# Places and semaphores of a gather ring: expected-free placement, and one semaphore count per four V rows

## The diff under test

A list made when the program is built gives each gather the place whose expected end is earliest. The expected end of a U row is nine gathers after its own, that of a V row thirteen gathers after the last of its quad. The order of the gathers and their number stay. The semaphores of landing no longer belong to places: U gathers count on 14 in turn, and the four gathers of a quad count on one of four. TensorE therefore has one wait ahead of a quad where it had four.

```diff
+QUADS_IN_RING = 4
...
+U_STAY, V_STAY = 9, 13
+
+def places(order):
+    row = {n: key for key, n in order.items()}
+    free, last, out = [0] * RING, [None] * RING, []
+    for n in range(len(row)):
+        kind, k = row[n]
+        at = min(range(RING), key=lambda i: (free[i], i))
+        out.append((at, last[at]))
+        end = n + U_STAY if kind == "u" else order["v", QUAD * (k // QUAD) + QUAD - 1] + V_STAY
+        free[at], last[at] = end, n
+    return out
...
-        landed = [sem(f"landed{i}") for i in range(RING)]
+        u_landed = [sem(f"u_landed{i}") for i in range(RING)]
+        quad_landed = [sem(f"quad_landed{i}") for i in range(QUADS_IN_RING)]
...
-        def await_tile(eng, kind, n):
-            at = order[kind, n]
-            eng.wait_ge(landed[at % RING], 16 * (at // RING + 1))
-            return ring[:, at % RING, :]
+        place_of = places(order)
+        def await_u(eng, n):
+            eng.wait_ge(u_landed[n % RING], 16 * (n // RING + 1))
+            return ring[:, place_of[order["u", n]][0], :]
+        def await_quad(eng, n):
+            eng.wait_ge(quad_landed[n % QUADS_IN_RING], 16 * QUAD * (n // QUADS_IN_RING + 1))
+            return [ring[:, place_of[order["v", QUAD * n + i]][0], :] for i in range(QUAD)]
...
-            def gather(at, table, idx):
-                if at >= RING:
-                    kind, n = gathers[at - RING]
+            def gather(at, table, idx, landed):
+                at, before = place_of[at]
+                if before is not None:
+                    kind, n = gathers[before]
                     if kind == "u":
                         pool.wait_ge(dots_done, n + 1)
                     else:
                         pool.wait_ge(summed, n // QUAD + 1)
-                pool.indirect_dma_start(ring[:, at % RING, :], None, table,
-                                        ...).then_inc(landed[at % RING], 16)
+                pool.indirect_dma_start(ring[:, at, :], None, table,
+                                        ...).then_inc(landed, 16)
...
-                tiles = [await_tile(pe, "v", v_before(v) + QUAD * q + i) for i in range(QUAD)]
+                tiles = await_quad(pe, quads_before(v) + q)
```

More of the change, by code:

```diff
@@ L677, in gather @@
                         pool.wait_ge(summed, n // QUAD + 1)
-                pool.indirect_dma_start(ring[:, at % RING, :], None, table,
-                                        bass.IndirectOffsetOnAxis(ap=idx, axis=0)).then_inc(landed[at % RING], 16)
+                pool.indirect_dma_start(ring[:, at, :], None, table,
+                                        bass.IndirectOffsetOnAxis(ap=idx, axis=0)).then_inc(landed, 16)
             def item(kind, b, k):
@@ L690, in item @@
                             pool.wait_ge(sample_packed, 48)
-                    gather(order["u", n], u_table, u_idx[:, i, k:k + 1])
+                    gather(order["u", n], u_table, u_idx[:, i, k:k + 1], u_landed[n % RING])
                 elif kind == "v":
@@ L695, in item @@
                         pool.wait_ge(expertT_ready, b + 1)
-                    gather(order["v", n], v_table, v_idx[:, i, t:t + 1])
+                    gather(order["v", n], v_table, v_idx[:, i, t:t + 1], quad_landed[n // QUAD % QUADS_IN_RING])
             th = Threader(item)
@@ L948, in dot @@
                         dve.wait_ge(weight_ready, u)
-                row = await_tile(dve, "u", n)
+                row = await_u(dve, n)
                 ch.put(v_.tensor_tensor_reduce(out=row, in0=row, in1=ux_ps, scale=1.0, scalar=0.0,
```

## What the kernel has to compute

```python
def block(xblk):                      # 128 tokens
    q = (xblk @ w_q).reshape(PEER_BLOCK, PEER_HEADS, 2, PEER_HALF)
    s = jnp.einsum('thcd,hcnd->thcn', q, sub_keys)
    sv, si = lax.top_k(s, PEER_TOPK)
    ...
    top_s, pos = lax.top_k(cand, PEER_TOPK)
    expert = jnp.take_along_axis(cidx, pos, axis=-1)
    g = jax.nn.softmax(top_s, axis=-1)
    u = u_table[expert]
    hid = jax.nn.gelu(jnp.einsum('thkd,td->thk', u, xblk), approximate=False)
    v = v_table[expert]
    return jnp.einsum('thk,thkd->td', g * hid, v)
```

## The kernel as it stood

| what | before |
|---|---|
| median of three runs | 3616.26 us |
| profiled execution, its own time | 3620.96 us |
| its span | 3619.0 us |
| PE busy | 1946.4 us (54%) |
| DVE busy | 2034.9 us (56%) |
| POOL busy | 2098.1 us (58%) |
| bytes moved by DMA | 1285.93 MB, 355 GB/s |
| of these the gathers' queue (q0) | 1140.99 MB, 82.4% of 16 engines' span |
| U gathers, V gathers | 1088 and 1088, 954 and 973 ns each on POOL |

### Profiler output for the unedited kernel

How to read it: one execution, slowest core, us unless ns; L and a number is a source line. 1 busy time by engine, 2 the same in 40 slices (tenths; PEclk the granted TensorE clock), 3 DMA queues, 4 the chain that set the end, 5 groups by cost and what they waited for, 6 DMA issues and landing times. The chain is left out here.

```text
span 3619.0 us, 24344 instructions
## 1 busy us (share of the span) xinstructions
PE 1946.4 (54%) x7864; PEld 779.5 (22%) x7864; DVE 2034.9 (56%) x4553; ACT 311.9 (9%) x706; POOL 2098.1 (58%) x2183
## 2 busy tenths in 40 slices
PE   6875744864763457457634366567534323323446
PEld 4444311333320112233201022222201000000001
DVE  1389757567658674765475744765576644443120
ACT  2111011011100010111000010110000000000000
POOL 0044524655557675666566765666566766666665
PEclk9885876975886669768866588678766555566669
DMA  6487966998999999999999999999999999999998
GB/s 226 169 326 265 405 241 218 402 402 329 373 405 377 358 369 403 404 350 398 405 388 345 350 384 403 389 354 406 375 354 359 359 385 362 381 369 382 363 372 312
DMA packets 385837, 1285.93 MB, mean 355 GB/s; under 512 B 39408, under 2 KB 45296, under 8 KB 385712
## 3 DMA queue, kind: packets, MB, share of 16 engines
q0 software_dynamic: 313344, 1140.99, 82.4%
q1 hardware_dynamic: 69904, 134.48, 10.2%
q10 hardware_dynamic: 2464, 8.91, 0.6%
HBM read 1274.50 MB, written 9.44 MB: 355 GB/s over the span
## 5 line engine op out<-in xcount | busy, mean ns | idle before, releaser
L950 DVE CUSTOM_DVE_ANT_0 ring<-ring,ps 128x1024 f32<-128x1024 f32 x1088 | 1298.0, 1218 | 942.2 <-DMA ring<-in_peer_u_dram,u_idx 809.0
L1267 PE MATMUL ps<-ring,spread 128*32 128x512 f32 x4352 | 872.3, 904 | 1226.0 <-DMA ring<-in_peer_v_dram,v_idx 1088.2
L678 POOL DMA_INDIRECT ring<-in_peer_u_dram,u_idx x1088 | 1038.0, 954 | 810.7 <-issue 288.6
L678 POOL DMA_INDIRECT ring<-in_peer_v_dram,v_idx x1088 | 1058.4, 973 | 691.5 <-issue 289.8
L1319 PE MATMUL ps<-wbuf,actT 128*128 128x512 f32 (+2 forms) x1536 | 680.4, 599 | 25.4 <-issue 21.7
L1267 PEld LDWEIGHTS ps<-ring,spread 128*32 128x32 f32 x4352 | 178.7, 142 | 1832.6 <-issue 1751.3
L1319 PEld LDWEIGHTS ps<-wbuf,actT 128*128 128x128 f32 (+1 forms) x1536 | 284.9, 191 | 430.6 <-issue 421.5
L1023 DVE MAX8 work<-work 128x8 f32<-128x128 f32 (+3 forms) x432 | 108.8, 322 | 78.3 <-ACT work L919 69.5
L1027 DVE FIND_INDEX8 work<-work 128x8 uint32<-128x128 f32 (+3 forms) x432 | 133.8, 329 | 10.2 <-issue 10.1
L748 ACT COPY spread<-weightT 128x16 f32<-128x16 f32 x64 | 14.1, 220 | 924.1 <-remote 491.0
L1319 PE MATMUL ps<-wbuf,ring 128*128 128x512 f32 (+1 forms) x192 | 88.7, 624 | 3.7 <-DMA wbuf<-in_w_in_dram 1.7
(11 more groups left out here) (155 smaller groups left out, 1256.7 us busy)
## 6 DMA issues: line engine op xcount, KB each, us to landing
wbuf<-in_w_in_dram SPq DMA_DIRECT2D x55, 1024.0 KB
wbuf<-in_peer_w_q_dram SPq DMA_DIRECT2D x40, 1024.0 KB
wbuf<-in_w_out_dram SPq DMA_DIRECT2D x20, 1024.0 KB
ring<-in_peer_u_dram,u_idx POOLq DMA_INDIRECT x1088
ring<-in_peer_v_dram,v_idx POOLq DMA_INDIRECT x1088
x_v<-x_scratch ACTq DMA_DIRECT2D x8, 512.0 KB
out_dram<-x_v ACTq DMA_DIRECT2D x8, 512.0 KB
x_in<-in_x_prompt_dram SPq DMA_DIRECT2D x7, 512.0 KB
```

The lines of the kernel that those rows point to most:

```text
L678: pool.indirect_dma_start(ring[:, at % RING, :], None, table, bass.IndirectOffsetOnAxis(ap=idx, axis=0)).then_inc(landed[at % RING], 16)
L950: ch.put(v_.tensor_tensor_reduce(out=row, in0=row, in1=ux_ps, scale=1.0, scalar=0.0, op0=ALU.mult, op1=ALU.add, accum_out=hidden[:, k:k + ...
L1267: mm = pe.matmul(ps[j:j + 32, B_ACC + c, :], spread[:, at:at + 32], tile[:, 512 * c:512 * c + 512], start=(t % 32 == 0), stop=(t % 32 == 3 ...
```

## Timing with the edit

Slower: a run takes 1.0% more time than it did.

The changed kernel took 3654.58 us (median of eight runs, 3651.13 to 3670.37); the kernel before, in the same comparison, took 3620.29 us. The ratio is 1.0104, with a 95% interval of 1.0087 to 1.0122: slower by 1%. The forecast was 3598 us, with a range of 3565 to 3627 us. The profiled execution after the change took 3671.03 us, longer than any of the eight, so its rows show the kind of loss better than its size.

The account below looks back on a forecast made before the run. Transfers were taken to bound the kernel from 1000 us on, leaving gains where DMA runs dry: 16 to 20 us before 1000 us, with small later gaps adding or taking a few. Forecast 3598 us, range 3565 to 3627 us.

Parts of the forecast that it names:

- the transfers set the pace: From 1000 us on: DMA engines 0.98 to 1.00 busy, 1.43 us for a gather that only the transfers limit.
- can only turn one wait of GpSimd into another: From 1000 us on: the change moves no byte less, so it was expected to gain nothing in transfers there.
- The expected gain: 400 to 1000 us, DMA share 0.88: four or five waits for TensorE shrink by 4 us, giving 16 to 20 us.
- the longest wait for TensorE: Between 400 and 1000 us, where V gathers follow V gathers: the 40.49 us wait of GpSimd stays.
- The distances: Where U and V mix in fours: U places back after about 11 gathers instead of 14, V after about 15.
- VectorE's expert choice: Before 1000 us: ten of VectorE's 36 waits grow by 4 us, giving about 3636 us; slower had chance 0.14.
- The one wait per quad: On TensorE: a single wait on a quad removes instructions, worth nothing, since TensorE waits for the transfers anyway.

## Looking back

### Why the prediction was wrong

**The main cause.** The list takes places from U rows early to give V rows more time. 626 of the 1088 U places came back after 10 gathers instead of 14. VectorE reads U rows in a fixed order between the steps of its other work (attention, retention, norms, expert choice), so a step that makes it wait leaves U rows unread. GpSimd, which issues all gathers in one order, then stops sooner, and the DMA engines run out of work. From 1000 to 2700 us GpSimd's waits for VectorE rose from 14.6 to 226.1 us, and the DMA share fell from 1.00 to 0.97 up to 1800 us and from 0.98 to 0.96 beyond: 42 us of idle transfer, of a profiled span that grew by 50 us. With the expected stay of a U row set from 9 to 13 gathers, after which each gather waits for the same reader as before the change and everything else is kept, the kernel took 0.9982 of the time before instead of 1.0104.

**The step that failed.** The prediction said that from 1000 us on the transfers set the pace, and that there the change "can only turn one wait of GpSimd into another". The first half was right. The second took the full DMA share as a property of the stretch, when it rested on a reserve: the DMA engines stayed at 1.02 through a wait of 7.20 us because enough gathers had been issued before it. The change shortens that reserve by four gathers for more than half of the U rows. At 1.43 us for a gather that only the transfers limit (560 in 800 us, before the change), that is 4 x 1.43 = 5.7 us, an estimate. The wait of 10.20 us near 1539 us shows the hole: shares of 0.30, 0.00, 0.03 and 0.62 in four stretches of 2.5 us.

**The expected gain.** The prediction looked for 16 to 20 us between 400 and 1000 us, where the DMA share was 0.88, from four or five waits for TensorE that shrink by 4 us. This did not come. GpSimd's waits for TensorE did fall there, from 150.1 to 110.3 us, but those for VectorE rose from 39.3 to 63.7 us, and the share stayed at 0.88. That the longest wait for TensorE, 40.49 us, would stay was right (41.2 us).

**The distances were right, their price was not.** The prediction had U places back after about 11 gathers (mean 11.6) and V places after about 15 (15.0), and it named VectorE's expert choice as the way to a slower kernel, at 3636 us with a chance of 0.14. That was the right mechanism, but put before 1000 us and on the wrong steps. It costs time from 1000 to 2700 us. Of GpSimd's eleven waits for VectorE over 5 us there, nine stood behind steps of attention or retention, one behind norms, one behind a U row that landed late, and none behind the expert choice. The prediction gave no reason for the low chance; that VectorE hardly made GpSimd wait in this stretch before (14.6 us in 47 waits, none over 0.5 us) would seem to support it. But a wait that short tells that 14 gathers are enough, not that 10 are.

**The one wait per quad** was priced at nothing, and that held: with the new semaphores, and each gather waiting for the same reader as before, the ratio is 0.9982 (0.9960 to 1.0003). The Trainium skill ("DMA: Bandwidth & Descriptors", section "Why a DMA increments its semaphore by 16 and not by 1") says that only the full count tells that all the data has landed; by that, one wait for all four rows ends when the last of four waits would, and the run agrees.

**Was there room the other way?** No: with the stays at 17 and 11, U places came back after 15.7 gathers on average and V places after 10.8 instead of 12.5, and the kernel took 1.0066 of the time before, with 221.7 us of waits for TensorE from 1000 to 2700 us instead of 174.5. Part of that loss was longer transfers, some 16 us in the gathers' queue, whose cause is open. Of the four ways tried to share out 14 places (U and V stays of 13 and 13, 9 and 13, 11 and 13, 17 and 11), the first, the plain turn, was the fastest.

### What to carry to other kernels

Where one queue issues in a fixed order for several readers, the places are one reserve, and a distance back that is too short for any one reader stops the queue for all: taking from a reader that makes nobody wait is safe only if its longest pause is covered by what is left. A full DMA share in a profile is held up by gathers issued ahead; before cutting how far the issuer may run ahead, look at the longest pause of each reader (before the change, from 1000 to 2700 us, VectorE paused up to 18.7 us between two U products with the next row ready) and compare it with that distance in time (an estimate: 14 x 1.43 = 20 us before, 10 x 1.43 = 14 us after, and 12 x 1.43 = 17 us with twelve places in turn, which cost 0.47%). The comparison is rough, for it leaves out the time that a gather takes to land, and these lists are all that was tried. The sum of an issuer's waits for one reader is a poor measure of loss: it can take the place of waits for another, and a wait costs nothing until the transfers under way are done.

### What the runs showed that was not expected

- Two places fewer for all (12 in turn, ratio 1.0047 to the kernel before) cost less than 14 places dealt unevenly (1.0104).
- The waits for TensorE became fewer with more room for V, 16 instead of 42 from 1000 to 2700 us, but the longest grew from 11.1 to 15.4 us.
- The pause of VectorE before L1111 near 1532 us was 14.71 us after the change. The same instruction, in its turn near 1500 us, waited 1.15 us in the kernel before and 1.44 us with the new semaphores and the plain turn. The releaser has no name in the profile, but the trace has the count that this step waits for: it rose at 1532.72 us, 0.02 us before the step, and only TensorE's retention matmuls at L1423 raise it. The last of them is recorded from 1518.92 us. From 1521.95 to 1531.89 us TensorE's records show one matmul every 0.8 to 2.1 us. So the pause came from TensorE, and the same holds for one of 14.49 us near 2334 us; these two lie behind two of the three longest waits of GpSimd for VectorE from 1000 to 2700 us. What held TensorE up, and whether the change had a part in it, is open; that the U rows behind the pause stopped GpSimd is what the rows show.
